# Hybrid attention and product-key expert block: the experts' gathers and per-token dots replaced by two dense sweeps over all experts

## The chip, the cores and the metric

The kernel runs on one core of one Trainium2 chip. The metric is device time in microseconds (us) from launch to the last output, here the median of 3 runs.

## What is computed

Two layers (D = 1024) over 512 latent and 256 context tokens, all in float32. Each layer: modulated RMSNorm, one input projection, four head groups (latent attention, windowed, neighbourhood, retention), an output projection with a gated residual; then another modulated RMSNorm and the expert stage. The last layer makes outputs for the 512 latent tokens only. The expert stage, cut to what matters:

```python
q = (xb @ wq).reshape(tb, 8, 2, 128)                       # 8 heads
s1 = einsum("thd,nd->thn", q[:, :, 0], sub_k1)             # 128 keys a side
s2 = einsum("thd,nd->thn", q[:, :, 1], sub_k2)
v1, i1 = top_k(s1, 16); v2, i2 = top_k(s2, 16)
top_s, pos = top_k(v1[..., :, None] + v2[..., None, :], 16)  # over 256 candidates
eid = i1 * 128 + i2 at pos                                 # 8 x 16 of 16384 experts a token
gate = softmax(top_s)
a = einsum("td,tkd->tk", xb, expert_u[eid])
w = gelu(a) * gate
out = einsum("tk,tkd->td", w, expert_v[eid])
```

Tokens are handled in tiles of 128: 6 tiles in layer 0 (2 of context, 4 latent), 4 in layer 1, so 10 tile bodies and 1280 token rows in all. Each row uses 128 experts out of 16384.

## The kernel before, in words

The kernel is written engine by engine, with semaphores between them. In each layer come, in this order: norm and transposes, the input projection in chunks of 512 columns (`rows_chunk`, line 500), three attentions, retention, the output projection (line 500 again, with `yT`), a residual and the second norm (lines 1672, 1674, 1491, 1492), and the expert stage.

The expert stage goes tile by tile (`tile_body`). POOL gathers for each of the 128 slots (head, rank) one row of 2048 floats (U and V side by side, tensor `uv`) for each of the 128 tokens: one indirect DMA of 1 MB (line 1946) into a ring of 9. DVE dots U with the token (line 1814), ACT makes gelu of the 128 values (line 1375), DVE multiplies by the gate (line 1821) and spreads two slots' weights on diagonals of 64 x 64 (line 1825), and TensorE adds diagonal times V to PSUM with four matmuls on quarters of the array (lines 972 to 975), which run side by side. The queries (`query`, line 909) and key scores (line 920) of the first tiles are cut in pieces between these, the top-16 choice (`choose_keys`, `choose_pairs`, lines 1684 to 1718) lies between DVE's dots one tile ahead, and 8 of the next layer's row blocks (line 955, the list `AHEAD`) run in the last tile of layer 0.

The input weights go through `wring`, three slots of 1 MB, filled by SP's queue in order (`send`).

```python
v.tensor_tensor_reduce(uvr[:, slot, 0:D], h2[:, t, :], uvr[:, slot, 0:D], 1.0, 0.0, ALU.mult, ALU.add,
                       adot[:, s_:s_ + 1]).then_inc(S("dot"), 1)
g.indirect_dma_start(uvr[:, slot, :], None, a["uv"],
                     bass.IndirectOffsetOnAxis(ap=istages[i % 2][:, s:s + 1], axis=0)).then_inc(S(f"uv{slot}"), 16)
```

Of the kernel before, what the change touches and what calls it, by code (L numbers as in the profile page):

```python
# [9 lines left out]
F32 = mybir.dt.float32  # L10
U32 = mybir.dt.uint32
# [39 lines left out]
FIRST_GROUP = (CT, TILES - CT)  # L51
HEADS_UPFRONT = 2
HEAD_PAIRS = TOPK // 2
BLOCKS_A_PAIR = 3
CHOOSE_AT = 5
REST_PAIRS = 52
LAST_TABLES_AT = 8
NEXT_TABLES_AT, NEXT_SCALE_AT = 4, 12
AHEAD_TILES = TILES - 1
AHEAD = [("rkv", t) for t in range(AHEAD_TILES)] + [("gate", t) for t in range(CT, AHEAD_TILES)]  # L60
AHEAD_AT = 26
AHEAD_BLOCKS = 2
UVRING = 9
DGRING = 8
BATCH = 2
# [21 lines left out]
def constants():  # L87
# [13 lines left out]
    def rope(dim):  # L101
# [14 lines left out]
        "c_iota": np.tile(np.arange(TOPK, dtype=np.float32), (P, 1)),  # L116
# [40 lines left out]
def first_layer_counts():  # L157

    c = {}
    for value, names in (  # L160
        (TILES, "c0 c0r c1 c1r c4 c4e c5 c5d c5e ckn ckr cks kd qe qt rke rkt sqe sqt u vme vmm "
                "gr gv oc inner osq pfb rg rm ro ry rye ryt xa xf"),
        (PH * TILES, "ge gx"),
        (PH * TILES // 2, "istg0 istg1"),
# [26 lines left out]
def ring_at(layer, i, s):  # L191

    n = SLOTS * (i + TILES * layer) + s
    return n % UVRING, 16 * (n // UVRING + 1), (n - UVRING) // BATCH + 1


def groups(layer):

    tiles = list(range((0, CT)[layer], TILES))
    return tiles[:FIRST_GROUP[layer]], tiles[FIRST_GROUP[layer]:]  # L200


def query_done(n_, j):

    if n_:
        return next(q for q in range(REST_PAIRS) if KD * 2 * PH * (q + 1) // REST_PAIRS >= KD * (j + 1))
    return (KD * (j + 1) - 1 - 2 * KD * HEADS_UPFRONT) // BLOCKS_A_PAIR


def keys_at(n_, j):  # L210
    return query_done(n_, j) + 2


def scores_at(n_, j):
    return query_done(n_, j) + 5


def chosen_at(h):
    return scores_at(0, 2 * h + 1) + 2


def later_cols(n_, j):

    return P if n_ == 0 and j < 2 * HEADS_UPFRONT else 0


def made_late(layer):

    return list(range(AHEAD_TILES if layer else 0, TILES))


def next_norm_at(t):
    return NEXT_SCALE_AT + 1 + 2 * t


def ahead_done_at(n):
    return AHEAD_AT + KD * (n + 1) // AHEAD_BLOCKS


def rows_early(layer):  # L240

    return 3 if groups(layer)[1] else TILES - CT
# [17 lines left out]
def build(nc, a, out):  # L260
    ctx = ExitStack()
    with ctx:
# [26 lines left out]
        iota = sb("iota", [P, TOPK])  # L289
# [54 lines left out]

        uvr = view(0, [UVRING, 2 * D])
        qTb = view(72 * K, [2, NLAT]); stage = view(76 * K, [2, NLAT])
        nrow = view(72 * K, [2, D]); spill = view(72 * K, [2, CH])
        scn = view(80 * K, [2, 2, NKEYS])
        tk = view(82 * K, [2, NKEYS]); cand = view(83 * K, [TOPK, TOPK]); cand2 = view(84 * K, [TOPK * TOPK])
        oh = view(85 * K, [TOPK, TOPK]); v12 = view(86 * K, [2, TOPK]); i12 = view(86 * K + 32, [2, TOPK], U32)  # L350
        i12f = view(86 * K + 64, [2, TOPK]); pos = view(86 * K + 96, [TOPK], U32); pab = view(86 * K + 112, [2, TOPK], U32)
        pabf = view(86 * K + 144, [2, TOPK]); sel = view(86 * K + 176, [2, TOPK]); gs = view(86 * K + 208, [2, PH])

        mod_late = (yT[:, 6, 0:CH], yT[:, 7, 0:CH])
# [1645 lines left out]
```

## Time and profile before

| what | value |
|---|---|
| runs | 4795.84 us median (4794.54 to 4800.92) |
| span of the profiled execution | 4791.6 us |
| time around the span, against the median | 4.2 us |
| TensorE busy / weight loads | 3206.0 / 1258.0 us |
| DVE busy | 3126.9 us |
| POOL busy | 1501.8 us |
| ACT busy | 901.6 us |
| moved by DMA | 1502.98 MB |

The profiled execution's own time is its span and what lies around it; no separate time of it is listed, so its span plus the 4.2 us is taken to stand for the median. A busy TensorE need not be one at its peak: each float32 matmul of the program is two instructions in the trace, and the four quarter matmuls count together as one busy stretch.

### The profile page before, as it was taken

Reading aid. Unit: us, or ns where it says so; the run is one execution under the profiler, and the core shown is the slowest. Engines: PE = TensorE matmul, PEld = TensorE weight load, DVE = VectorE, ACT = ScalarE, POOL = GpSimd, SP = SyncE. Lnnn points to the kernel's source line nnn. Section 1 sums busy time; section 2 is a strip of 40 time slices with the busy share of each in tenths; the row PEclk is TensorE's granted clock in tenths of the full one; section 3 lists DMA queues with packets and bytes.
Section 4 is the critical chain, followed back from the end, with each engine's and each line's share of the span. In section 5 each row is a group of like instructions: output and inputs, shape, how many; then the busy total and the mean of one; then the engine's idle time right before and its main releaser. Section 6 shows DMA issues by size and latency. Waiting matters only on the chain.

```text
span 4791.6 us, 48940 instructions
## 1 busy us (share of the span) xinstructions
PE 3206.0 (67%) x16288; PEld 1258.0 (26%) x16288; DVE 3126.9 (65%) x8345; ACT 901.6 (19%) x2458; POOL 1501.8 (31%) x1376
## 2 busy tenths in 40 slices
PE   6889888755885544555555677897896555555555
PEld 2455454321331111111111223555432111111111
DVE  1241344787777878778778862514487777877886
ACT  1341321111111111111112111422111111111211
POOL 0000010444433444444443430001144444444443
PEclk8989889877998788767776888887998777776777
DMA  4242303999999999999999991011699999999998
GB/s 146 90 151 70 128 27 135 414 405 411 415 418 405 413 415 403 420 414 405 418 415 389 401 416 41 12 53 54 230 401 392 409 415 418 403 416 416 400 417 347
DMA packets 295132, 1502.98 MB, mean 314 GB/s; under 512 B 25600, under 2 KB 85376, under 8 KB 131040
## 3 DMA queue, kind: packets, MB, share of 16 engines
q0 software_dynamic: 185888, 1347.13, 68.4%
q1 hardware_dynamic: 77504, 121.14, 7.4%
q10 hardware_dynamic: 31488, 31.60, 1.9%
q8 instruction: 128, 2.10, 0.2%
q14 instruction: 124, 1.02, 0.1%
HBM read 1487.11 MB, written 12.66 MB: 313 GB/s over the span
## 4 chain that ended last, share of the span: by engine, by line
DVE 39%; PE 29%; DMA 19%; issue 7%; ACT 4%; POOL 1%; DVEq 1%; SPq 0%; ACTq 0%; POOLq 0%
DMA X<-in_uv_dram,X 17%; DVE X L1814 16%; PE ps L500 8%; PE ps L972 6%; PE ps L683 2%; DVE X L1825 2%; PE ps L724 2%; ACT X L1375 2%; DVE X L1715 1%; DVE X L1713 1%; DVE X L1716 1%; PE ps L695 1%; DVE X L1821 1%; POOL X L1946 1%; PE ps L751 1%
## 5 line engine op out<-in xcount | busy, mean ns | idle before, releaser
L972 PE MATMUL ps<-X 64*64 64x512 f32 x2560 | 1642.0, 775 | 1334.2 <-DVE X L1825 1323.3
L1946 POOL DMA_INDIRECT X<-in_uv_dram,X x1280 | 1425.8, 1114 | 2138.4 <-PE ps L975 1661.3
L1814 DVE CUSTOM_DVE_ANT_0 X<-yT,X 128x1024 f32<-128x1024 f32 x1280 | 1531.9, 1223 | 326.7 <-DMA X<-in_uv_dram,X 283.6
L973 PE MATMUL ps<-X 64*64 64x512 f32 x2560 | 1642.1, 775 | 0.0
L975 PE MATMUL ps<-X 64*64 64x512 f32 x2560 | 1642.0, 775 | 0.0
L974 PE MATMUL ps<-X 64*64 64x512 f32 x2560 | 1642.0, 775 | 0.0
L972 PEld LDWEIGHTS ps<-X 64*64 64x64 f32 x2560 | 359.5, 163 | 2536.4 <-DVE X L1825 1858.3
L1375 ACT ACTIVATE X<-X 128x1 f32<-128x1 f32 x1280 | 258.1, 203 | 2333.5 <-DVE X L1814 2264.2
L975 PEld LDWEIGHTS ps<-X 64*64 64x64 f32 x2560 | 359.9, 163 | 0.0
L973 PEld LDWEIGHTS ps<-X 64*64 64x64 f32 x2560 | 359.8, 163 | 0.0
L974 PEld LDWEIGHTS ps<-X 64*64 64x64 f32 x2560 | 359.5, 163 | 0.0
L909 PE MATMUL ps<-hT,wring 128*128 128x512 f32 (+3 forms) x768 | 300.6, 531 | 0.0
L500 PE MATMUL ps<-wring,hT 128*128 128x512 f32 (+2 forms) x608 | 248.6, 569 | 2.0 <-ACT X L1233 0.8
L1825 DVE TENSOR_TENSOR X<-wukv,X 128x128 f32<-128x128 f32 x640 | 187.6, 293 | 68.0 <-DVE X L1821 2.8
L1821 DVE TENSOR_TENSOR X<-X 128x2 f32<-128x2 f32 x640 | 103.2, 161 | 185.4 <-ACT X L1375 171.9
L1916 POOL TENSOR_TENSOR X<-X 128x256 f32<-128x256 f32 x32 | 23.2, 726 | 569.5 <-DVE att L1566 559.8
L1562 DVE TENSOR_REDUCE att<-ps 128x1 f32<-128x512 f32 (+3 forms) x120 | 87.1, 726 | 168.9 <-PE ps L683 166.6
L909 PEld LDWEIGHTS ps<-hT,wring 128*128 128x128 f32 x768 | 139.5, 202 | 147.6 <-issue 134.8
L683 PE MATMUL ps<-X 64*128 64x256 f32 (+3 forms) x464 | 163.9, 488 | 11.5 <-ACT X L1187 8.0
L500 PE MATMUL ps<-wring,yT 128*128 128x512 f32 x320 | 144.4, 613 | 8.7 <-DVE X L1672 3.8
L500 PEld LDWEIGHTS ps<-wring,hT 128*128 128x128 f32 x608 | 113.0, 191 | 131.9 <-issue 130.3
L695 PE MATMUL ps<-ident,X 128*128 128x128 f32 x512 | 97.6, 324 | 58.3 <-ACT X L1194 58.3
(274 smaller groups left out, 3485.8 us busy)
## 6 DMA issues: line engine op xcount, KB each, us to landing
wring<-in_ada_w_dram SPq DMA_DIRECT2D x48, 1024.0 KB
wring<-in_w_in_dram SPq DMA_DIRECT2D x28, 1024.0 KB
wring<-in_peer_wq_dram SPq DMA_DIRECT2D x24, 1024.0 KB
X<-in_uv_dram,X POOLq DMA_INDIRECT x1280
wring<-in_w_out_dram SPq DMA_DIRECT2D x8, 1024.0 KB
X<-scores ACTq DMA_DIRECT2D x64, 128.0 KB
X<-mods ACTq DMA_DIRECT2D x15, 512.0 KB, 6.6
scores<-X ACTq DMA_DIRECT2D x16, 256.0 KB
```

What stands on the lines that cost most here:

```text
L500: m = pe.matmul(ps[:, t, c0:CH], hT_or_y[0][:, k, t * P:(t + 1) * P], wring[:, g % WRING, kk, c0:CH], start=(k == 0), stop=(k == KD - 1))
L683: m = pe.matmul(ps[:, 2 * (i % 2) + at // 512, at % 512:at % 512 + c], q, k[:, first + done:first + done + c], start=True, stop=True)
L909: m = pe.matmul(ps[:, 4 + j % 2, at:N], by_columns(wq[0])[:, k, j % 2 * P:(j % 2 + 1) * P], hT[:, k, c0 + at:c0 + N], start=(k == 0), stop ...
L972: pe.matmul(ps[0:HD, h, :], dg(slice(0, HD), s), v0[0:HD], **ends)
L973: pe.matmul(ps[HD:P, 2 + h, :], dg(slice(HD, P), s), v0[HD:P], **ends)
L974: pe.matmul(ps[HD:P, h, :], dg(slice(0, HD), s + 1), v1[0:HD], **ends)
L975: m = pe.matmul(ps[0:HD, 2 + h, :], dg(slice(HD, P), s + 1), v1[HD:P], **ends)
L1375: nc.scalar.activation(agel[:, s:s + 1], adot[:, s:s + 1], ACT.Gelu).then_inc(S("gel"), 1)
L1814: v.tensor_tensor_reduce(uvr[:, slot, 0:D], h2[:, t, :], uvr[:, slot, 0:D], 1.0, 0.0, ALU.mult, ALU.add, adot[:, s_:s_ + 1]).then_inc(S("d ...
L1821: v.tensor_tensor(adot[:, both], agel[:, both], gstage[:, both], ALU.mult).then_inc(S("wt"), 1)
L1825: v.tensor_tensor(dgs[:, s_ % DGRING:s_ % DGRING + BATCH, :], ident2.unsqueeze(1).to_broadcast([P, BATCH, HD]), adot[:, both].unsqueeze(2) ...
L1946: g.indirect_dma_start(uvr[:, slot, :], None, a["uv"], bass.IndirectOffsetOnAxis(ap=istages[i % 2][:, s:s + 1], axis=0)).then_inc(S(f"uv{s ...
```

## The change

The expert stage no longer gathers. U is laid out transposed by the host (`ut`, blocks of 128 experts that share the first key), V in its own order (`v`). In each layer:

1. Norm of all tiles, then all 16 queries for all the layer's tokens at once (`query`), and key scores for all tiles. DVE chooses tile 0 meanwhile and the next two tiles (one in layer 1) after it.
2. First sweep, 128 blocks `b`: TensorE multiplies each block of U by all tokens, 8 products for 512 columns and in layer 0 another 8 for 256. ACT takes gelu of the whole 128 x tokens block and writes it to DRAM (`gel_d`).
3. Between the blocks (from block 24 to 119 in layer 0, 26 to 117 in layer 1) `gate_batch` makes the dense gates, 8 tokens at a time: DVE builds two one-hot matrices per token by comparison with `iota_all` (`one_hots`), POOL scales one by the gate, and one 128 x 128 x 128 matmul per token gives the token's gates over 128 x 128 experts. ACT moves them to a stage (`gate_out`), which goes to DRAM (`gate_d`).
4. Second sweep: in chunks of 8 blocks gelu values and gates come back, DVE multiplies them (`weigh`), and TensorE multiplies them by V into PSUM, 2 products of 512 columns for each tile and block. PSUM holds at most 4 tiles, so layer 0 goes through V twice, 3 tiles each time (`v_groups`); layer 1 once.

The row blocks of layer 1 that ran in layer 0's last tile (`AHEAD`) are again made in layer 1, and so are its first norm and transposes. The core of the diff:

```diff
-                for i in range(TILES - lo):
-                    gathers(i)
+                for b in range(batches(L)):
+                    i, k0 = b // (P // TB), TB * (b % (P // TB))
+                    if k0 == 0:
+                        g.wait_ge(S("tt"), B("tt", L) + i + 1)
+                    g.wait_ge(S("oe"), B("oe", L) + b + 1)
+                    r = one[:, b % 2, 0]
+                    g.tensor_tensor(r, r, turned(i)[:, 2, k0:k0 + TB].unsqueeze(2).to_broadcast([P, TB, P]), ALU.mult).then_inc(S("o1"), 1)
...
+TB = 8
+CB = 8
+FIRST_BATCH_AT, LAST_BATCH_AT = (24, 26), (119, 117)
+def v_groups(layer):
+    return ((0, 3), (3, 6)) if layer == 0 else ((0, 4),)
...
+                def by_halves(bank, w, k, start, stop):
+                    for at in range(0, N, CH):
+                        m = pe.matmul(ps[:, bank + at // CH, 0:min(CH, N - at)], w, hT[:, k, c0 + at:c0 + min(N, at + CH)], start=start, stop=stop)
+                    return m
...
+                def gate_batch(g):
+                    pe.wait_ge(S("o1"), B("o1", L) + g + 1)
+                    pe.wait_ge(S("o2"), B("o2", L) + g + 1)
+                    for u in (2 * g, 2 * g + 1):
+                        if u >= 2:
+                            pe.wait_ge(S("gv"), B("gv", L) + u - 1)
+                        for q in range(4):
+                            k = 4 * (u % 2) + q
+                            m = pe.matmul(ps[:, 4 + u % 2, q * P:(q + 1) * P], one[:, g % 2, 1, k, :], one[:, g % 2, 0, k, :], start=True, stop=True)
+                        m.then_inc(S("gu"), 1)
+
+                g, turned_ = 0, 0
+                for b in range(NKEYS):
+                    slot, landed = u_at(L, b // 2)
+                    if b % 2 == 0:
+                        pe.wait_ge(S(f"u{slot}"), landed)
+                    if b >= 2:
+                        pe.wait_ge(S("gl"), B("gl", L) + b - 1)
+                    for k in range(KD):
+                        m = by_halves(2 * (b % 2), u_ring[:, slot, b % 2, k * P:(k + 1) * P], k, k == 0, k == KD - 1)
+                    m.then_inc(S("ub"), 1)
...
+                def product(gi, b, j):
+                    a0, a1 = v_groups(L)[gi]
+                    slot, _ = v_at(L, NPAIRS * gi + b // 2)
+                    set_, _ = chunk_at(L, NCHUNK * gi + b // CB)
+                    w, _ = w_chunk(set_, (a1 - a0) * P)
+                    for h in range(2):
+                        m = pe.matmul(ps[:, 2 * j + h, :], w[:, b % CB, j * P:(j + 1) * P], v_slot(slot)[:, b % 2, h * CH:(h + 1) * CH],
+                                      start=(b == 0), stop=(b == NKEYS - 1))
+                    return m
...
+                def gelu(b):
+                    act.wait_ge(S("ub"), B("ub", L) + b + 1)
+                    if b >= GELS:
+                        act.wait_ge(S(f"gs{b % GELS}"), B(f"gs{b % GELS}", L) + 16 * (b // GELS))
+                    p0 = 2 * (b % 2)
+                    nc.scalar.activation(gel[:, b % GELS, 0:N], ps[:, p0:p0 + 2, :].rearrange("p a b -> p (a b)")[:, 0:N], ACT.Gelu).then_inc(S("gl"), 1)
+                    act.wait_ge(S("gl"), B("gl", L) + b + 1)
+                    act.dma_start(gel_d[L][b], gel[:, b % GELS, 0:N]).then_inc(S(f"gs{b % GELS}"), 16)
...
+                def one_hots(g):
+                    i, k0 = g // (P // TB), TB * (g % (P // TB))
+                    v.wait_ge(S("tt"), B("tt", L) + i + 1)
+                    if g >= 2:
+                        v.wait_ge(S("gu"), B("gu", L) + 2 * (g - 1))
+                    for w, done in ((0, "oe"), (1, "o2")):
+                        v.tensor_tensor(one[:, g % 2, w], iota_all[:, :].unsqueeze(1).to_broadcast([P, TB, P]),
+                                        turned(i)[:, w, k0:k0 + TB].unsqueeze(2).to_broadcast([P, TB, P]), ALU.is_equal).then_inc(S(done), 1)
...
+                def weigh(m):
+                    a0, a1 = v_groups(L)[m // NCHUNK]
+                    set_, landed = chunk_at(L, m)
+                    w, gt = w_chunk(set_, (a1 - a0) * P)
+                    v.wait_ge(S(f"wc{set_}"), landed)
+                    for b in range(CB):
+                        w_ = w[:, b, :].rearrange("p (s t) -> p s t", t=TSUB)
+                        v.tensor_tensor(w_, w_, gt[:, :, b * TSUB:(b + 1) * TSUB], ALU.mult).then_inc(S("wm"), 1)
```

On SP's queue the U blocks come in pairs of 1 MB into three slots, the V blocks in pairs of 1 MB into six; a chunk of gelu values and gates (`load_chunk(m)`) is asked for once the chunk two before it has been used up.

How the work stands on TensorE's queue in layer 0, right after the output projection, before (line 343 and on):

```order
L500 MATMUL ps<-wring,yT 128x512 x72
L863 MATMUL ps<-ident,yT 128x128 x8
L870 MATMUL ps<-hT,wring 128x128 x16
L878 MATMUL ps<-keysT,X 128x128 x2
L863 MATMUL ps<-ident,yT 128x128 x16
L870 MATMUL ps<-hT,wring 128x128 x16
```

and in the changed kernel (L880 are the transposes of the norm's rows, L893 the products of `by_halves`):

```order
L522 MATMUL ps<-wring,yT 128x512 x72
L880 MATMUL ps<-ident,yT 128x128 x48
L893 MATMUL ps<-hT,wring 128x512
L893 MATMUL ps<-hT,wring 128x256
L893 MATMUL ps<-hT,wring 128x512
```

The queries of one tile that stood there are now all tiles' norm transposes, and then queries over all 768 columns. The rows of the kernels' first 342 groups on TensorE, up to this place, are the same.

At the start of layer 0's second sweep in the changed kernel, the last U products and the first V products (L977 is `product`; a row of x36 is three pairs of blocks for 3 tiles, `yT` and `hT` now hold the V slots):

```order
L893 MATMUL ps<-hT,X 128x512
L893 MATMUL ps<-hT,X 128x256
L977 MATMUL ps<-yT,X 128x512 x36
L977 MATMUL ps<-hT,X 128x512 x36
L977 MATMUL ps<-yT,X 128x512 x36
```

Nothing else stands between them on that queue; before, this stage was single 64x512 products of lines 972 to 975.

## Rows read from the trace of the kernel before

**Rows 1.** Page, part 2: DMA share in tenths and GB/s in 40 slices
```profile
DMA  4242303999999999999999991011699999999998
GB/s 146 90 151 70 128 27 135 414 405 411 415 418 405 413 415 403 420 414 405 418 415 389 401 416 41 12 53 54 230 401 392 409 415 418 403 416 416 400 417 347
```

**Rows 2.** Page, part 5: line, engine, operation, count | busy us, mean ns | idle before
```profile
L972 PE MATMUL ps<-X 64*64 64x512 f32 x2560 | 1642.0, 775 | 1334.2 <-DVE X L1825 1323.3
L1814 DVE CUSTOM_DVE_ANT_0 X<-yT,X 128x1024 f32<-128x1024 f32 x1280 | 1531.9, 1223 | 326.7 <-DMA X<-in_uv_dram,X 283.6
```

**Rows 3.** Stretches: PE, PEld, DVE, ACT, POOL busy, PEclk (granted clock), DMA share, GB/s
```profile
735.90:797.80 61.90, 61.90 (x145) 27.41 (x145) 24.51 (x33) 5.91 (x13) 0.00 (x0) 1.00 0.32 108
...
712.00:795.00 83.00, 81.69 (x192) 36.17 (x191) 25.12 (x36) 9.54 (x25) 6.26 (x6) 0.98 0.25 83
0.00:798.00 798.00, 688.36 (x2808) 365.41 (x2809) 240.67 (x618) 201.35 (x481) 41.24 (x53) 0.90 0.29 100
```

**Rows 4.** Timeline of TensorE, layer 0, around the output projection's end: start us, us, count
```profile
735.89 62.07 PE L500 MATMUL ps<-wring,yT 128*128 128x512 f32 x144 [0.71 <-ACT yT L1277]
797.80 1.04 PE L863 MATMUL ps<-ident,yT 128*128 128x128 f32 x8
801.98 3.81 PE L870 MATMUL ps<-hT,wring 128*128 128x128 f32 x32 [3.15 <-ACT hT L1288]
```

**Rows 5.** Timeline of TensorE, layer 0, input projection by columns
```profile
447.73 7.03 PE L761 MATMUL ps<-hT,wring 128*128 128x512 f32 x16
454.60 3.62 PE L763 MATMUL ps<-hT,wring 128*128 128x256 f32 x16
458.05 7.03 PE L761 MATMUL ps<-hT,wring 128*128 128x512 f32 x16
```

**Rows 6.** Groups of TensorE by line and form: 128-column products; weight loads
```profile
L909 PE MATMUL ps<-hT,wring 128*128 128x128 f32 x64 | 9.6, 319 | 0.0
...
L500 PEld LDWEIGHTS ps<-wring,yT 128*128 128x128 f32 x320 | 62.5, 197 | 88.4 <-issue 80.4 <-DVE X L1649 4.2 <-DVE X L1672 2.0
```

**Rows 7.** Timeline of DVE, layer 0: first norm's last tiles; last residual
```profile
71.92 1.23 DVE L1492 TENSOR_TENSOR X<-X,yT 128x1024 f32<-128x1024 f32 x1
...
74.57 1.22 DVE L1492 TENSOR_TENSOR X<-X,yT 128x1024 f32<-128x1024 f32 x1
...
798.73 0.69 DVE L1674 TENSOR_TENSOR xs<-xs,X 128x512 f32<-128x512 f32 x1
```

**Rows 8.** Timeline of TensorE at the ends of stages
```profile
78.93 9.33 PE L585 MATMUL ps<-hT,wkr 128*32 128x512 f32 x16 [1.11 <-ACT hT L1103]
...
2882.04 0.81 PE L975 MATMUL ps<-X 64*64 64x512 f32 x1
...
2898.01 9.49 PE L585 MATMUL ps<-hT,wkr 128*32 128x512 f32 x16 [1.11 <-ACT hT L1103]
...
3396.66 1.04 PE L863 MATMUL ps<-ident,yT 128*128 128x128 f32 x8
...
4776.95 1.06 PE L975 MATMUL ps<-X 64*64 64x512 f32 x1
```

**Rows 9.** Timeline of DVE: layer 0's last residual, layer 1's first norm
```profile
2887.94 1.22 DVE L1790 TENSOR_TENSOR xs<-xs,X 128x1024 f32<-128x1024 f32 x1
2892.11 0.17 DVE L1488 RECIPROCAL stat<-stat 128x1 f32<-128x1 f32 x1 [2.95 <-ACT stat L1074]
```

**Rows 10.** Timeline of DVE: first and last operation of one head's choice
```profile
807.01 0.49 DVE L1684 MAX8 X<-X 128x8 f32<-128x128 f32 x2
...
816.49 0.42 DVE L1716 TENSOR_REDUCE X<-X 128x16 f32<-128x256 f32 x1
```

**Rows 11.** Page, part 3: queue, packets, MB, share of 16 engines' span
```profile
q1 hardware_dynamic: 77504, 121.14, 7.4%
q10 hardware_dynamic: 31488, 31.60, 1.9%
```

**Rows 12.** Groups of POOL by line and form
```profile
L1925 POOL TENSOR_TENSOR X<-X 128x512 f32<-128x512 f32 x10 | 13.0, 1308 | 99.3 <-ACT X L1261 80.6 <-ACT X L1258 18.7
```

More of the change, by code:

```diff
@@ L50 @@
 MLA_SCALE = float(MLA_QK) ** -0.5
[L51 to L65, printed above, removed]
+NPAIRS = NKEYS // 2
+USLOTS, VSLOTS, GELS = 3, 6, 4
+TB = 8
+TSUB = 32
+CB = 8
+NCHUNK = NKEYS // CB
+CHOSEN_AHEAD = (3, 2)
+FIRST_BATCH_AT, LAST_BATCH_AT = (24, 26), (119, 117)
+EXP_AT = ((3, 16, 29), (3, 22))
 def col_starts():
@@ L188, in first_layer_counts, with u_at, v_at, chunk_at @@
     return c
[L191 to L242, printed above, removed]
+def v_groups(layer):
+    return ((0, 3), (3, 6)) if layer == 0 else ((0, 4),)
+def u_at(layer, u):
+    n = u + NPAIRS * layer
+    return n % USLOTS, 16 * (n // USLOTS + 1)
+def v_at(layer, p):
+    slot = p % VSLOTS
+    before = len(range(slot, NPAIRS * len(v_groups(0)), VSLOTS)) if layer else 0
+    return slot, 16 * (before + p // VSLOTS + 1)
+def chunk_at(layer, m):
+    n = m + NCHUNK * len(v_groups(0)) * layer
+    return n % 2, 32 * (n // 2 + 1)
+def batches(layer):
+    return (TILES - (CT if layer else 0)) * P // TB
+def batch_at(layer, g):
+    return FIRST_BATCH_AT[layer] + g * (LAST_BATCH_AT[layer] - FIRST_BATCH_AT[layer]) // (batches(layer) - 1)
+def exp_batch(layer, i):
+    return P // TB * (i - CHOSEN_AHEAD[layer] + 1)
 def att_base(kind, layer):
@@ L569, in norm_transposes @@
                 def norm_transposes(tag, tiles, rows):
-                    for i, t in list(enumerate(tiles))[AHEAD_TILES if L else 0:]:
+                    for i, t in enumerate(tiles):
                         pe.wait_ge(S("n_h"), nb_(tag, L) + i + 1)
@@ L853, in _ @@
                 hT_or_y[0] = hT
-                first, rest = groups(L)
-                early = rows_early(L)
                 def turn_row(i):
@@ L1099, in norm @@
                 def norm(tag, tiles):
-                    for i, t in list(enumerate(tiles))[AHEAD_TILES if L else 0:]:
+                    for i, t in enumerate(tiles):
                         act.wait_ge(S("n_ht"), nb_(tag, L) + i + 1)
@@ new lines, in _ @@
+                g, turned_, exps = 0, 0, 0
+                for b in range(NKEYS):
+                    gelu(b)
+                    if exps < len(EXP_AT[L]) and EXP_AT[L][exps] == b:
+                        exp_gates(exps)
+                        exps += 1
+                    while turned_ < len(tiles) and batch_at(L, max(0, P // TB * turned_ - 4)) - (0 if turned_ else 3) <= b:
+                        turn_out(turned_)
+                        turned_ += 1
+                    while g < batches(L) and batch_at(L, g) <= b:
+                        gate_out(2 * g)
+                        gate_out(2 * g + 1)
+                        g += 1
+                        if exps >= CHOSEN_AHEAD[L] and exps < len(tiles) and g == exp_batch(L, exps):
+                            exp_gates(exps)
+                            exps += 1
```

762 lines of the change are left out of this document (285 added, 477 removed).

## The prediction, as put on record before the changed kernel ran

> **What bounds the kernel now.** I read the page first. Its slices show two long stretches with the DMA engines full at 390 to 420 GB/s [rows 1]: the two expert stages. They last from 797.8 us [rows 4] to 2882.8 and from 3396.7 to 4778.0 [rows 8], 3466 us of 4791.6. In them 1280 gathers of 1.05 MB bring 1342 MB, which at 410 GB/s is 3273 us: the transfers set the pace. The groups say the same: DVE's dots wait for the gathers (284 us in all), TensorE idles 1334 us before its products and is led there by DVE [rows 2]. So TensorE has room, but what counts is how much time it needs for the work that the change gives it. Outside these stages TensorE is the busiest engine (688 of the first 798 us, [rows 3]), and each microsecond of it there is on the path.
>
> **What a product costs.** Outside the quarter-array form, a float32 product of 512 columns is two instructions: 144 instructions took 62.07 us without a gap, at granted clock 1.00, the upper level of 2.4 GHz [rows 3, 4], so 0.431 us each and 0.86 us a product. Eight products of 512 and eight of 256 columns repeat after 458.05 - 447.73 = 10.32 us [rows 5]. That is exactly the work of one U block in layer 0. One of 512 alone, eight times, is 6.88 us, a U block of layer 1. A product of 128 columns with new weights is 2 x 3.81/32 = 0.238 us [rows 4].
>
> **What goes.** The gathers, DVE's dots, ACT's 1280 small gelus, the diagonals, the quarter products: all 3466 us of the two stages, with the 8 row blocks of layer 1 that lay in them.
>
> **What comes, in order of TensorE's queue.** The program up to the output projection's end is unchanged: 797.8.
> 1. Norm to first query, layer 0: the last residual ends at 799.4; three tiles' norms follow at 2.65 us each and 3.1 us for transposes and copy (75.8 to 78.93) [rows 7, 8]. TensorE then starts at the lower level, 1.2 GHz: after an idle stretch 16 instructions took 9.49 us where 7.03 is usual [rows 5, 8], so +2.5. It is 813.0.
> 2. Queries: 16 x 10.32 + 96 key-score products x 0.238 = 187.9, and 1.5 until DVE has copied the last scores: 1002.4. DVE's choice of a head takes 9.9 us [rows 10], and its copies of two blocks of scores about 2.2 (512 columns are 0.69, [rows 7]), under the 23.5 of two queries: hidden.
> 3. First sweep, layer 0: 128 x 10.32 = 1321.0. Gates: 768 tokens x 0.238 = 182.8. 18 transposes at 0.13 [rows 4]: 2.3. To 2508.5.
> 4. Second sweep, layer 0: 128 blocks x 6 tiles x 2 products = 1536 x 0.86 = 1321.0, and 1.5 to start. To 3831.0. The evacuation of the first three tiles lies behind the other tiles' last eight blocks (13.8 us a tile).
> 5. To layer 1's first product: 2.6 for two DVE operations of 1.22; 2.95 for squares and root [rows 9], six norms at 2.65, 3.1: 24.6. To 3855.6.
> 6. Layer 1 up to the output projection's end: 3396.66 - 2898.01 = 498.7 [rows 8], plus the 8 returned row blocks, 64 x 0.86 = 55.0. To 4409.3.
> 7. Norm of one last tile, 1.6 + 2.65 + 3.1 = 7.4 as in 1, +2.5: 4419.2. Queries 16 x 6.88 + 64 x 0.238 + 1.5 = 126.8: 4546.0.
> 8. First sweep 128 x 6.88 = 880.6, gates 512 x 0.238 = 121.9, transposes 1.6: 5550.1.
> 9. Second sweep 1024 x 0.86 + 1.5 = 882.1: 6432.2.
> 10. End: before, 4791.6 - 4778.0 = 13.6 from the last product, of which 6.3 for a five-step evacuation (2882.85 to 2889.16, [rows 8, 9]); now 2.6: 9.9. To 6442.1.
>
> With the 4.2 us by which the median lies above the span: **6446 us**, against 4795.8. The sweeps alone are 4403 us and the gates 305; together they cost 4708 where 3466 went.
>
> **What I cost at nothing, and what covers it.** DVE: a batch of 8 tokens needs two comparisons of 128x1024 (1.22 each by the same form in [rows 7]) and half a choice at most, 7.4 us, beside 12.2 us of TensorE a batch. Before the first batch in layer 0 DVE must choose 24 heads, 24 x 9.9 + 16 x 1.1 = 255 us; TensorE gives it 188 + 21 x 10.32 = 405. In layer 1 it is 171 against 125 + 23 x 6.88 = 284. POOL's 128x1024 multiply is twice the 1.31 of a 512 one [rows 12], 2.6 us a batch, and only it and DVE wait for each other. ACT: gelu of 768 columns and two copies of 512, under 4 us a block. DMA: U comes at 1 MB per 20.6 us, a third of what the hardware queues do. In the second sweep, layer 0 needs 4.2 MB of V and 3.1 MB of weights in 8 blocks, 41.3 us; these queues moved 121 MB in 7.4% of the span, 342 GB/s, and 1 KB pieces at 347 [rows 11], so 7.3 MB takes 21 us; in layer 1 8.4 MB in 55.0 us. All in all 671 MB replace 1342.
>
> **Two rules against the rows.** Weight loads of 0.197 us lie wholly inside the 0.431 us spacing of the products [rows 4, 6]. The Trainium skill, TensorE: Matmul & The Clock Gate, section "Part 3: Packing small matmuls", says that a weight load overlaps products in flight only when they use different row groups; full-array products never do. By that rule this kernel would be far slower (a rival below); the trace speaks against it.
> The 128-column product costs 0.238 in one place and 2 x 0.150 = 0.300 in another (9.6 us for 64, [rows 6]). I take the first: it has the same shape of work, weights new each time and nothing between, at full clock. The same page, section "Back-to-back issue gap", has 81 ns for a stream of 128-column products with their weight loads where one alone spaces 56; scaled to a quarter of 0.431, that is an estimate of 0.155 an instruction, and the sum would be 6538. The rows have both values, so it only marks the upper side.
>
> **Rivals.**
> - *Granted clock falls in the long sweeps.* No stretch of the trace is dense for over 62 us. If the sweeps had the first 798 us' mean, 0.90 [rows 3], they would take 4708/0.90: 6969 us. Against: it is 1.00 wherever the engine has no gap, and 0.98 in 83 us with two small ones. Chance 0.04.
> - *Chunks of weights come late.* At the 146 GB/s of the first slice [rows 1], 7.3 MB takes 50.3 us of 41.3 and 8.4 MB 57.5 of 55.0: +9.0 x 32 and +2.5 x 16, 6774 us. Against: that slice asked for no more than it got. Chance 0.04.
> - *DVE's choice is late for the first batches.* At twice its time, 510 against 405 and 342 against 284: 6609 us. Chance 0.02.
> - *Weight loads stand bare.* 0.197 more for each load. A U block of layer 0 has 32 loads, of layer 1 16, each V product 2: (4096 + 2048 + 3072 + 2048) x 0.197 = 2219, so 8665 us. This is what the page's rule gives. Chance 0.01.
> - *The other side: a product of the sweeps is one instruction, not two.* Then the sweeps cost 2202 less, and the kernel is faster at 4244 us; the turning point is 0.54 us a product (1650 of 4403 saved). For: nothing in the names of the operands forbids it. Against: every 128x512 float32 product of the trace is two, and ut, v and the weights are float32 too. Chance 0.01.
>
> The order of instructions shows the products where the change says, so that it does something else is no case.
>
> **How the numbers follow.** The forecast has 0.88. Low side: TensorE idles 110 of the first 798 us [rows 3], and layer 1's part up to the output projection has the same waits; if most of the 55 us of returned row blocks fall into them, 6400. High side: clock 0.98 on 4708 is +96, gates at 0.300 are +79: 6621. Range 6400 to 6620; it leaves the rivals out. Faster (by over 0.2%, about what a measurement here can tell) only with the last rival: 0.01; same 0.00; slower 0.99.
>
> **What would show it.** TensorE busy over 97% in the sweeps at clock 1.00; a U block every 10.32 us (12.2 with gates) and 6.88 us; 0.86 us a V product; DMA under half busy; layer 1's V sweep ending near 6432 us. Wrong if TensorE waits for DVE or a transfer in the sweeps, if the clock is below 0.97 there, or if the gate products take 0.30.

## The result, and the profile after

| | before | changed |
|---|---|---|
| median of 4 runs | 4796.1 us (4794.5 to 4800.9) | 6418.9 us (6415.1 to 6421.4) |
| ratio, 95% interval | | 1.338 (1.336 to 1.340) |
| span of the profiled execution | 4791.6 us | 6417.4 us |
| mean granted clock of TensorE | 0.82 | 0.97 |
| predicted | | 6446 us, range 6400 to 6620 |

The kernel is a third slower, 27 us better than forecast (0.4%), and the range holds it. The page of the changed kernel, parts 1, 2 and 4 (slices are a fortieth of the span, 160 us):

```profile
PE 6210.3 (97%) x19774; PEld 3286.9 (51%) x19774; DVE 1780.8 (28%) x4745; ACT 930.9 (15%) x1509; POOL 524.6 (8%) x256
...
PE   7899999999999999999999998989999999999999
...
DVE  1323337455531110000100023234645421000001
...
PEclk9889899999999999999999999889999999999999
DMA  3323111233333335555444531002233433544442
...
PE 94%; DVE 2%; ACT 2%; issue 1%; DMA 0%; SPq 0%; ACTq 0%; DVEq 0%
```

In the row DMA no slice is above 5 where [rows 1] had full ones, and the chain that ended last is TensorE's own in 94% of its length. The bound moved from the transfers, with VectorE (DVE) close behind them (experiment 10), to TensorE. The groups of part 5 (engine, tile, shapes, count | busy, mean ns of one | idle before):

```profile
L893 PE MATMUL ps<-hT,X 128*128 128x512 f32 (+1 forms) x6144 | 2228.9, 521 | 4.7 <-issue 4.7
L893 PEld LDWEIGHTS ps<-hT,X 128*128 128x128 f32 x6144 | 1155.4, 190 | 1002.0 <-issue 954.1
L977 PE MATMUL ps<-yT,X 128*128 128x512 f32 x2616 | 1129.4, 592 | 1.6 <-ACT X L1317 1.6
L977 PE MATMUL ps<-hT,X 128*128 128x512 f32 x2504 | 1081.0, 592 | 0.0
...
L942 PE MATMUL ps<-X 128*128 128x128 f32 x2560 | 311.6, 275 | 0.0
```

L893 are the products of the first sweep with U, L977 those of the second with V, L942 those that make the gates. Each float32 product of the source is two instructions. Their durations overlap, so the mean of one (592 ns) is more than the spacing; what counts is the idle time, 6.3 us over all four groups, and the busy sum. Where DVE used to be waited for [rows 2], nothing is. The windows are the four sweeps; the first sweep is cut in two at its first gate batch and its last 28 us are left out:

```profile
core 0: us, PE busy (x) PEld busy (x) DVE busy (x) ACT busy (x) POOL busy (x), PEclk, DMA share, GB/s
1002.60:1260.00 257.40, 257.39 (x800) 151.81 (x801) 160.51 (x643) 25.71 (x31) 5.55 (x2) 1.00 0.25 86
1260.00:2470.00 1210.00, 1210.00 (x4767) 783.77 (x4766) 425.15 (x1016) 284.54 (x310) 263.92 (x94) 1.00 0.34 123
2498.00:3819.00 1321.00, 1318.66 (x3072) 583.60 (x3072) 135.53 (x262) 0.16 (x1) 0.00 (x0) 1.00 0.51 179
4529.00:5529.00 1000.00, 996.53 (x3084) 505.12 (x3084) 376.91 (x1035) 215.13 (x272) 179.66 (x64) 1.00 0.39 139
5529.00:6405.00 876.00, 875.41 (x2040) 387.71 (x2041) 83.65 (x130) 6.15 (x11) 0.00 (x0) 1.00 0.42 148
```

TensorE is busy in all but 6 of 4664 us at granted clock 1.00, the upper of the two levels (2.4 GHz), with the DMA engines busy 0.25 to 0.51 of the time. These rows answer to [rows 3]: what the densest 62 us of the old trace showed holds for 1300 us on end. The timeline of TensorE at the seams of the program (start, duration, what, idle before it):

```profile
813.11 2.50 PE L893 MATMUL ps<-hT,wring 128*128 128x512 f32 x3 [1.11 <-ACT hT L1284]
...
1002.61 2.60 PE L893 MATMUL ps<-hT,X 128*128 128x512 f32 x7 [1.16 <-issue]
...
1261.02 1.95 PE L942 MATMUL ps<-X 128*128 128x128 f32 x16
1262.80 10.49 PE L893 MATMUL ps<-hT,X 128*128 128x512 f32 x32
1273.12 1.95 PE L942 MATMUL ps<-X 128*128 128x128 f32 x16
...
2498.21 1.98 PE L977 MATMUL ps<-yT,X 128*128 128x512 f32 x4 [0.90 <-ACT X L1317]
...
3809.85 7.03 PE L977 MATMUL ps<-yT,X 128*128 128x512 f32 x16
...
3841.50 9.03 PE L607 MATMUL ps<-hT,wkr 128*32 128x512 f32 x14 [1.11 <-ACT hT L1103]
...
4401.68 2.93 PE L893 MATMUL ps<-hT,wring 128*128 128x512 f32 x3 [1.11 <-ACT hT L1284]
...
4532.37 7.94 PE L893 MATMUL ps<-hT,X 128*128 128x512 f32 x14 [3.56 <-issue]
...
5529.59 1.99 PE L977 MATMUL ps<-yT,X 128*128 128x512 f32 x4 [0.69 <-ACT X L1317]
...
6405.19 3.60 PE L977 MATMUL ps<-hT,X 128*128 128x512 f32 x8
```

From these starts every step of the forecast can be read off. A U block with its gates repeats after 1273.12 - 1261.02 = 12.10 us.

### The profile page after: what moved, and what is told of

Its sections match the earlier page's. It is cut to its first block, busy times and chain, and to the rows that moved or that the text cites. A ratio compares the mean times of both kernels' runs of the same rounds, so it can differ in the third digit from the quotient of the medians.

```text
span 6417.4 us, 49257 instructions
## 1 busy us (share of the span) xinstructions
PE 6210.3 (97%) x19774; PEld 3286.9 (51%) x19774; DVE 1780.8 (28%) x4745; ACT 930.9 (15%) x1509; POOL 524.6 (8%) x256
## 4 chain that ended last, share of the span: by engine, by line
PE 94%; DVE 2%; ACT 2%; issue 1%; DMA 0%; SPq 0%; ACTq 0%; DVEq 0%
PE ps L893 39%; PE ps L977 34%; PE ps L522 7%; PE ps L942 4%; PE ps L705 2%; PE ps L746 1%; PE ps L717 1%; PE ps L783 1%; PE ps L773 1%; PE ps L573 1%; DVE att L1495 1%; PE ps L912 1%; ACT X L1194 0%; PE ps L855 0%; PE ps L852 0%
## 5 line engine op out<-in xcount | busy, mean ns | idle before, releaser
L893 PE MATMUL ps<-hT,X 128*128 128x512 f32 (+1 forms) x6144 | 2228.9, 521 | 4.7 <-issue 4.7
L893 PEld LDWEIGHTS ps<-hT,X 128*128 128x128 f32 x6144 | 1155.4, 190 | 1002.0 <-issue 954.1
L977 PE MATMUL ps<-yT,X 128*128 128x512 f32 x2616 | 1129.4, 592 | 1.6 <-ACT X L1317 1.6
L977 PE MATMUL ps<-hT,X 128*128 128x512 f32 x2504 | 1081.0, 592 | 0.0
L977 PEld LDWEIGHTS ps<-yT,X 128*128 128x128 f32 x2616 | 496.9, 190 | 627.5 <-issue 622.6
L977 PEld LDWEIGHTS ps<-hT,X 128*128 128x128 f32 x2504 | 475.8, 190 | 598.9 <-issue 594.8
L1815 POOL TENSOR_TENSOR X<-X,yT 128x1024 f32<-128x1024 f32 x96 | 269.5, 2807 | 1743.8 <-DVE X L1685 1743.8
L1685 DVE TENSOR_TENSOR X<-iota,yT 128x1024 f32<-128x1024 f32 x192 | 229.9, 1239 | 603.5 <-PE ps L942 505.6
L942 PEld LDWEIGHTS ps<-X 128*128 128x128 f32 x2560 | 310.4, 192 | 33.9 <-issue 29.2
L942 PE MATMUL ps<-X 128*128 128x128 f32 x2560 | 311.6, 275 | 0.0
L893 PE MATMUL ps<-hT,wring 128*128 128x512 f32 (+1 forms) x768 | 284.3, 527 | 2.2 <-ACT hT L1284 2.2
L893 PEld LDWEIGHTS ps<-hT,wring 128*128 128x128 f32 x768 | 145.4, 193 | 126.5 <-issue 117.6
L705 PE MATMUL ps<-X 64*128 64x256 f32 (+3 forms) x464 | 166.6, 495 | 11.5 <-ACT X L1187 8.0
## 6 DMA issues: line engine op xcount, KB each, us to landing
X<-gate SPq DMA_DIRECT2D x32, 1536.0 KB, 12.8
```

The lines of the kernel that those rows point to most:

```text
L705: m = pe.matmul(ps[:, 2 * (i % 2) + at // 512, at % 512:at % 512 + c], q, k[:, first + done:first + done + c], start=True, stop=True)
L893: m = pe.matmul(ps[:, bank + at // CH, 0:min(CH, N - at)], w, hT[:, k, c0 + at:c0 + min(N, at + CH)], start=start, stop=stop)
L942: m = pe.matmul(ps[:, 4 + u % 2, q * P:(q + 1) * P], one[:, g % 2, 1, k, :], one[:, g % 2, 0, k, :], start=True, stop=True)
L977: m = pe.matmul(ps[:, 2 * j + h, :], w[:, b % CB, j * P:(j + 1) * P], v_slot(slot)[:, b % 2, h * CH:(h + 1) * CH], start=(b == 0), stop=(b ...
L1685: v.tensor_tensor(one[:, g % 2, w], iota_all[:, :].unsqueeze(1).to_broadcast([P, TB, P]), turned(i)[:, w, k0:k0 + TB].unsqueeze(2).to_broa ...
L1815: g.tensor_tensor(r, r, turned(i)[:, 2, k0:k0 + TB].unsqueeze(2).to_broadcast([P, TB, P]), ALU.mult).then_inc(S("o1"), 1)
```

## The experiments

The theory to test (T): TensorE's count of instructions is the time, each at its spacing, and DVE, ScalarE, GpSimd and the transfers are all hidden behind it. The rivals are that DVE is late in places (D), or that the chunks of gelu values and gates are (C; the second expectation calls it rival D too). If T holds, the price of a float32 product is what makes the change lose, and that is tested as well. Beside these runs the kernel before took 4791 to 4799 us. Each time is of a single run, except where a ratio is given. The time at which the first U block starts, before anything that these edits are about, lay between 999 and 1009 us over the runs of the changed kernel and its variants, so a difference of under 10 us between single runs is not read.

### 1. Half of the U products

```
-                    for k in range(KD):
-                        m = by_halves(2 * (b % 2), ..., k, k == 0, k == KD - 1)
+                    for k in range(KD // 2):
+                        m = by_halves(2 * (b % 2), ..., k, k == 0, k == KD // 2 - 1)
```

> Leaves out half of the first sweep: each block of U is multiplied over 4 of 8 parts of the hidden dimension (the dots are wrong), everything else stays, all transfers too. Theory T (TensorE's products are the time): 128 x 5.16 + 128 x 3.44 = 1101 us less, 5318 us; DVE's batch (7.4 us while it still chooses) is then just above TensorE's 6.95, which may give 20 us back: 5318 to 5340. Rival D (transfers or DVE set a good part of the sweeps): under half of it is gained, above 5870 us.

Measured: 5485.5 us. This is neither number: 933 us less than the changed kernel, 145 more than the upper end of T. The waits of TensorE in this kernel (what waited <- for what: us in total, times, longest), and its timeline at the first gate batch:

```profile
PE ps L942 <- POOL X L1815: 111.0, 38, 46.8
...
PE ps L977 <- DVE X L1719: 14.0, 1, 14.0
```

```profile
1175.28 3.78 PE L942 MATMUL ps<-X 128*128 128x128 f32 x16 [46.78 <-POOL X L1815]
```

The U products were the time, as T says, but with them halved the gates come late, at the first batch and 37 times after. These waits and the one for DVE are 125 of the 167 us above 5318. I put the rest down to the lower granted clock around the waits: it was 0.67 from 1127 to 1200 us, and the 16 gate instructions of the row took 3.78 us where 16 of the changed kernel take 1.95. The run also dates the first batch: it can be multiplied 176 us after the sweep starts at 999.4. In the changed kernel 25 blocks, 258 us, stand before it. The forecast's cover was thinner than it said (see below), though it held.

### 2. Second sweep without the gates' transfers

```
-                    sp.dma_start(g, gate_d[L][...]).then_inc(S(f"wc{set_}"), 16)
-                        v.tensor_tensor(w_, w_, gt[:, :, b * TSUB:(b + 1) * TSUB], ALU.mult).then_inc(S("wm"), 1)
+                        v.tensor_tensor(w_, w_, w_, ALU.mult).then_inc(S("wm"), 1)
```

> Leaves out the gates' way back: the second sweep doesn't load the gate chunks (84 MB in 1 KB pieces) and squares the gelu values instead of multiplying them by gates. Theory T: TensorE's queue is the same, 6419 us within 10. Rival D (chunks are late in places): 50 us or more are gained.

DVE multiplies the gelus with themselves instead, so the work of the sweep stays and its values don't. Measured: 6423.4 us. Moving 84 MB less (714 instead of 798), over a fifth of what that sweep reads, gives nothing: the chunks are hidden, C is out.

### 3. Every gate product twice

```
-                            m = pe.matmul(ps[:, 4 + u % 2, q * P:(q + 1) * P], one[...], one[...], start=True, stop=True)
+                            for again in range(2):
+                                m = pe.matmul(ps[:, 4 + u % 2, q * P:(q + 1) * P], one[...], one[...], start=True, stop=True)
```

> Every gate product (128 columns, 1280 of them) is issued twice. Theory T with 0.224 us for one (12.11 - 10.32 over 8, as the trace of the changed kernel has it): 1280 x 0.224 = 287 us more, 6706 us. Rival (gate products are dearer in place of the U products around them, 0.300 each, or hidden by other waits): 6800, or under 6600 us.

Measured: 6705.2 us, 1 from the number expected, which is closer than single runs agree (the first U block starts 3 us later here). A U block with its gates repeats after 13.89 us in place of 12.10. 1280 more products cost 286.3 us: 0.224 each, wholly on the path that sets the time.

### 4. V in bfloat16

V is cast while it is loaded, now on GpSimd's queue, and DVE writes the weighted gelus in bfloat16. It changes the rounding of the second sweep's operands.

```
+        v_early = yT[...][:, 0:3 * D].bitcast(mybir.dt.bfloat16)...
-                        v.tensor_tensor(w_, w_, gt[:, :, b * TSUB:(b + 1) * TSUB], ALU.mult).then_inc(S("wm"), 1)
+                        v.tensor_tensor(w[:, b, ...].bitcast(mybir.dt.bfloat16)..., w_, gt[:, :, b * TSUB:(b + 1) * TSUB], ALU.mult).then_inc(S("wm"), 1)
+                    g.dma_start(v_slot(slot), a["v"][L, ...]).then_inc(S(f"v{slot}"), 16)
```

> Second sweep with bfloat16 operands: V is cast by the DMA that loads it (now on POOL's queue, still read as 4 bytes), the weights by DVE's multiply. Theory T with the cost of a product in its float32 passes: a product falls from 0.858 to a quarter, 0.215 us, TensorE needs 330 and 220 us, and the transfers become the bound: 234 MB and 134 MB at 342 GB/s, 685 and 392 us in place of 1318 and 879: about 5300 us; at 410 GB/s 5110. Rival P (a product's time goes by its columns and fixed costs, whatever the type, or weight loads set it at 0.38 a product): no change, 6419, or 2 x 2560 x 0.19 = 973 us for the sweep, 5195 with TensorE still busy over 95% of it.

Measured: 5225.4 us, within the expectation. TensorE's timeline and its window in the middle of the new second sweep:

```profile
2621.66 7.93 PE L965 MATMUL ps<-hT,X 128*128 128x512 bf16 x36
2629.43 7.93 PE L965 MATMUL ps<-yT,X 128*128 128x512 bf16 x35
```

```profile
2500.00:3170.00 670.00, 383.90 (x1557) 167.11 (x1586) 151.96 (x281) 15.32 (x25) 92.22 (x130) 0.77 1.01 255
```

A product is one instruction now, and 36 of them start (2629.43 - 2621.66)/36 = 0.216 us apart (granted clock 1.00 over them): a quarter of the 0.858 that the float32 product takes. The Trainium skill, FP8 and Floating Point Precision, section "TensorE Precision Notes", says true float32 needs four passes through the array; the two rows agree, since the float32 product is two instructions that each take twice the 0.216. The sweep is no longer TensorE's: it is idle 43% of the window (granted clock 0.77 over it), and the DMA engines are full (share 1.01). This also rules out rival P, whose second number (5195) is close to the measured one: it wanted TensorE busy over 95% of the sweep. The two second sweeps fell from 2198 us to some 1000, and not to the 553 that 2560 products at 0.216 would take.

As a control, the changed kernel in float32 with V's loads moved to the same queue:

> Only the queue that asks for V changes, SP's to POOL's; float32 everywhere. It is the control for the runs with cast loads. Theory T: no change, 6419 within 10. Rival (the gain of the bfloat16 second sweep came from the queue): over 100 us less.

Measured: 6423.3 us. The queue is not the cause; the type is.

### 5. U in bfloat16 too

```
+        u_ring = view(0, [USLOTS, D])....bitcast(mybir.dt.bfloat16)...; hT16 = view(12 * K, [KD, TOK // 2])....bitcast(mybir.dt.bfloat16)...
-                        m = by_halves(2 * (b % 2), u_ring[...], k, k == 0, k == KD - 1)
+                        m = by_halves(2 * (b % 2), u_ring[...], k, k == 0, k == KD - 1, hT16)
+                        g.dma_start(u_ring[:, slot, :, :], a["ut"][L, ...]).then_inc(S(f"u{slot}"), 16)
```

> The first sweep in bfloat16 too: U is cast by its loads on POOL's queue, the hidden rows have a bfloat16 copy; gates stay float32. Theory T: TensorE's first sweeps fall from 1496 and 997 to 330 + 172 and 220 + 115, and DVE becomes the bound: 16 heads' choice x 10.1, 96 batches x 2.45, 24 more choices = 640 + 20 in layer 0, 80 + 157 + 160 + 15 in layer 1: 5225 - 836 - 585 = 3804 us. Rival (loads cast on POOL's queue come too late between its gate products, or ACT's gelus bind): 4100 us or more. Under 4796 in any case if TensorE's float32 passes were what the change paid for.

U's loads move to GpSimd's queue with this, and ScalarE makes a second copy of the hidden rows; neither was tried alone. Measured: 4093.6 us, 290 above the number expected and at the edge of the rival's (4100 or more), and 698 us below the kernel before (4791). So the float32 products are what the change paid for. The waits of TensorE:

```profile
PE ps L959 <- DVE X L1702: 400.9, 24, 33.4
...
PE ps L924 <- POOL X L1811: 272.5, 42, 64.5
```

L1702 is DVE's multiplication of gelus by gates, which itself waits 858 us for the chunks; L1811 is GpSimd's product for a gate batch. With most of TensorE's work gone, both hidden costs that the forecast named as rivals come out.

### 6. Gelus and gates stored in bfloat16

The two intermediates in DRAM and their tiles get the type bfloat16 (`gel_d`, `gate_d`, `gel`, `g_stage`, `w_chunk`).

> As both_bf16, and gelu values and gates are kept in bfloat16 in DRAM: 8 blocks of layer 0's second sweep read 5.8 MB in place of 7.3, in pieces of half the length. If the second sweep goes by bytes read, it falls from about 1003 to 797 us: some 205 under both_bf16, 3600 us. If it goes by the number of pieces (768 and 512 bytes now), it stays within 50 us of both_bf16.

Measured: 4060.9 us: almost nothing for 168 MB fewer (630 to 462). I read this at first as a sign that the number of pieces counts, since it is the same. The sweeps, read from the starts of the first and last products of each, say otherwise:

| us | first sweep, layer 0 | second, layer 0 | first, layer 1 | second, layer 1 |
|---|---|---|---|---|
| both in bfloat16 (5) | 834 | 621 | 558 | 352 |
| stored in bfloat16 (6) | 894 | 553 | 599 | 289 |
| larger pieces (7) | 899 | 481 | 605 | 261 |
| both, later gates (8) | 902 | 478 | 604 | 263 |
| tokens innermost (9) | 807 | 477 | 546 | 261 |

The second sweeps fell by 131 us; the first ones rose by 101. Both of my alternatives named the second sweep alone. The groups of ScalarE in experiments 5 and 6 show the other side: its copy of a gate unit (4 tokens' gates) out of PSUM, the same 512 values a partition, took 2.4 times as long with a 2-byte output.

```profile
L1312 ACT ACTIVATE X<-ps 128x512 f32<-128x512 f32 x160 | 160.3, 1078 | 220.1 <-PE ps L924 220.1
```

```profile
L1312 ACT ACTIVATE X<-ps 128x512 bf16<-128x512 f32 x160 | 374.7, 2593 | 162.9 <-PE ps L924 144.2
```

### 7. Larger pieces, or a third set of one-hots

> both_bf16_stored with chunks of 16 blocks instead of 8, so the gates' pieces are 1,024 bytes and half as many; gelu's pieces (768 and 1,024 bytes) and all bytes as before. Theory N (the second sweep waits for its transfers, and the number of pieces on the chunks' queue is part of their time): in the stretch of 600 us in the middle of layer 0's second sweep that queue took 30.5% of the DMA engines, 183 us, some 60% of its pieces are gates: half of them gone is worth 40 to 60 us there, less in layer 1: 3970 to 4020 against 4061. Rival V (V itself, read as 4-byte values and written as 2-byte ones, holds 59.5% of the engines there and sets the pace whatever the chunks do): 4050 to 4070.

> both_bf16_stored with three sets of one-hot matrices instead of two, nothing else. TensorE waited 270 us for GpSimd's product of a gate batch, 42 times, in the first sweeps. Theory B (DVE is slow only because it alternates: a choice of 10.1 us, then two one-hots of 1.1 that wait for TensorE to free one of two sets): a third set takes away the alternation, and DVE's own work from the first batch on, 24 choices x 10.1 + 96 batches x 2.2 = 453 us in layer 0 against the 717 us taken, sets the end: 100 to 260 us less, 3800 to 3960. Rival D (DVE's own work, with the waits inside its chains, already sets the pace): 4040 to 4065.

```
-CB = 8
+CB = 16
```

```
-        one = view(60 * K, [2, 2, TB, P]); g_first = view(76 * K, ...)
+        one = view(60 * K, [3, 2, TB, P]); g_first = view(84 * K, ...)
```

Measured: 3979.2 us with larger pieces (81.7 less, inside N's range), 4076.8 with three sets (no gain). At the same bytes, layer 0's second sweep is 72 us shorter (40 to 60 expected), as theory N says. The edit halves the gates' pieces, but it also asks for twice as much ahead at a time, and no run separates the two. Theory B falls: the first sweep of layer 0 took 894 us with three sets as with two, so the alternation of DVE was not it.

### 8. The two together, with the first gate batch at block 60

```
-FIRST_BATCH_AT, LAST_BATCH_AT = (24, 26), (119, 117)
-EXP_AT = ((3, 16, 29), (3, 22))
+FIRST_BATCH_AT, LAST_BATCH_AT = (60, 26), (119, 117)
+EXP_AT = ((5, 36, 60), (3, 22))
```

> both changes together, chunks of 16 blocks and three sets of one-hots, and in layer 0 the first gate batch at block 60 instead of 24 with ScalarE's exponentials at blocks 5, 36 and 60 instead of 3, 16 and 29, so that neither ScalarE nor TensorE stands still for DVE's choices in the first 175 us of the sweep. If theories N and B both hold and add up: 3700 to 3850, ratio to the kernel before 0.77 to 0.80. If only the order matters: the 65 us that TensorE waits for the first batch and the 44 for the exponential come off where DVE was not the bound, so at most 110: 3950 to 4000. If DVE's chain sets the pace in any case: within 20 of 4061.

Measured: 3980.0 us (3973 to 3993), ratio to before 0.830 (0.828 to 0.832), the same as with larger pieces alone. In layer 0's first sweep TensorE's long waits went (the longest for GpSimd fell from 64 to 17.5 us, the one of 44 for the exponential to 0.7). The sweep is no shorter for it. Its windows, with larger pieces alone and in this run:

```profile
1006.60:1905.70 899.10, 586.99 (x3603) 422.44 (x3604) 617.58 (x1654) 563.58 (x344) 316.48 (x163) 0.84 0.44 104
```

```profile
1009.30:1911.40 902.10, 638.70 (x3603) 458.00 (x3604) 621.31 (x1653) 567.85 (x344) 316.82 (x163) 0.81 0.44 104
```

TensorE is idle 49 us less, and busy 52 us longer with the same 3603 instructions, at a mean granted clock of 0.81 in place of 0.84. The start order was not the bound either. It could be DVE's chain, as the rival says, or the slow copy; the next run tells.

### 9. The copy with the tokens innermost

```
-g_stage[r % 2][:, :, at:at + 4].rearrange("p i t -> p t i"), ps[:, 4 + u % 2, :].rearrange("p (t i) -> p t i", i=P),
+g_stage[r % 2][:, :, at:at + 4], ps[:, 4 + u % 2, :].rearrange("p (t i) -> p i t", i=P),
```

> the kernel of run spread, with one edit: ScalarE's copy of a gate unit (4 tokens x 128) into the 2-byte staging tile walks the 4 tokens innermost, so that it writes runs of 8 bytes instead of single 2-byte values 64 bytes apart. With 4-byte staging this copy took 1.08 us, with 2-byte staging 2.59, and the first sweep of layer 0 grew from 834 to 894 us, layer 1's from 558 to 599. Theory S (the scattered 2-byte write makes the copy slow, and the copy holds TensorE through its two banks): the copy falls to 0.9 to 1.6 us and the two first sweeps by 60 and 40 us or more: 3820 to 3890 against 3980. Rival D (the sweep goes by DVE's chain and GpSimd; the copy is slow but beside it): the copy is faster, the time within 20 of 3980. Rival O (the copy's time goes by the values read out of order in PSUM): it stays at 2.6 us or grows, and so does the time.

Measured: 3819.6 us (3818.7 to 3824.6), ratio to before 0.796 (0.795 to 0.797). The group of ScalarE, and one of DVE:

```profile
L1312 ACT ACTIVATE X<-ps 128x512 bf16<-128x512 f32 x160 | 95.1, 597 | 212.0 <-PE ps L924 211.7
```

```profile
L1668 DVE TENSOR_TENSOR X<-iota,X 128x1024 f32<-128x1024 f32 x128 | 239.7, 1939 | 16.7 <-PE ps L924 16.7
```

The same values out of the same banks take 0.60 us instead of 2.59: theory S holds, and O falls. The two first sweeps give 95 and 58 us of the 165 between the two profiled executions; another 8 lie before the first sweep, which started at 1009.3 and at 1001.7, and have nothing to do with the copy. Now DVE's chain is the bound of the first sweep: in layer 0 it is busy 483.9 of the 520 us from 1180 to 1700 and hardly waits, while TensorE waits 203 us for the gates' chain in that sweep and 290 in both layers.

### 10. The kernel before, gathering U's rows alone

```
-                        g.indirect_dma_start(uvr[:, slot, :], None, a["uv"],
+                        g.indirect_dma_start(uvr[:, slot, 0:D], None, a["uv"],
```

> The kernel before with gathers of the U half of each row only (4 KB in place of 8); the diagonals multiply what is left of the U row, so V is left out of the result. Theory G (before, the gathers' bytes set the pace): the expert stages fall from 3466 us until DVE stops them: DVE is busy 3127 us in all, some 2700 in the stages, so about 2850 to 3000 us, total 4180 to 4330. Rival (gathers were bound by the number of their descriptors or by POOL, or by DVE's chain with its waits already): total 4600 to 4800.

The products then multiply U's row in place of V's. Measured: 4474.0 us, between both expectations. Windows of the kernel before, and of this one, in the same stretch of the expert stage:

```profile
1000.00:2000.00 1000.00, 607.46 (x3412) 180.95 (x3414) 782.50 (x2101) 154.90 (x469) 418.42 (x374) 0.83 1.01 411
```

```profile
1000.00:2000.00 1000.00, 633.51 (x3760) 187.09 (x3752) 860.47 (x2347) 172.53 (x521) 478.25 (x421) 0.84 0.71 239
```

With half the bytes the DMA engines have room (0.71) and the chain that ended last is DVE's (58%). So the transfers did set the pace before, as the forecast read it, but DVE's chain of dots stood only some 320 us behind them. So halving the gathers alone gives no more than that; the change leaves gathers and dots behind together, and pays with TensorE. The run also bounds a comparison that was not made: the kernel before with its rows in bfloat16 would move half the gathered bytes as well, and by this run that is worth some 320 us to it.

## Why the prediction was right, step by step

All numbers are starts in the timeline above; "forecast" is the prediction's own step.

1. *First query*: 813.11, forecast 813.0. That it fits this well is luck. The output projection ended at 800.3 and not at 797.8, although the program up to there is unchanged (granted clock 0.88 over it, 0.90 before). The way from there to the query took 12.8 us and not 15.2, because the slow products for which 2.5 us were counted come behind its start.
2. *Queries*: first U block at 1002.61, forecast 1002.4. The slow start lies in here (granted clock 0.91 over the first 17 us); the smaller price of the key scores (see 3) makes up for it.
3. *First sweep, layer 0*: 1495.6 us to the first V product, forecast 1506.1 and 1.5. The block is 10.32 as taken; the gates were mis-sized: 12.10 - 10.32 = 1.78 us for 8 products, 0.223 each, where I took 0.238 from [rows 4]: I divided the duration of 32 instructions by 32, and it holds the tail of the last one too. 768 x 0.015 = 11.5, nearly all of the difference. Experiment 3 confirms 0.224. The other value that was weighed, 0.300, is out; so is the estimate of 0.155 us an instruction that I scaled from the Trainium skill, TensorE: Matmul & The Clock Gate, section "Back-to-back issue gap": it is 0.112 here, 4% above a quarter of the 0.429 of 512 columns.
4. *Second sweep, layer 0*: 2498.2 to 3816.9, 1318.7 us, forecast 1321.0: 0.8585 a product.
5. *To layer 1's first product*: 24.6, forecast 24.6.
6. and 7. *Layer 1 to the first query*: 560.2, forecast 563.6, of which 2.5 are again the slow start that comes behind the query: the first 32 instructions of the queries took 16.6 us where 13.9 is usual. *Queries*: 130.7, forecast 126.8, by that and by a wait of 3.56 us before the first U block where 1.5 was taken.
8. and 9. *Layer 1's sweeps*: 997.2 and 879.2, forecast 1005.6 and 880.6; again the gates, 512 x 0.015 = 7.7.
10. *End*: 8.6 after the last product, forecast 9.9; outside the span 1.5 instead of 4.2. Wherever the record has both for one execution, its time lies 1.8 to 2.0 us above its span, so the 4.2 held a difference between executions.

Together this is 27 us below the forecast, of which the gates are 19. The mechanism was right; the gate product is the term that was mis-sized.

**What was costed at nothing.** Transfers: right (experiment 2), though the DMA engines were busy 0.51 of the time in layer 0's second sweep and not under half. That U asks for a third of what the hardware queues do was a slip: 1.05 MB in 20.6 us are 51 GB/s, a seventh of 342. DVE: right in the outcome, wrong in the account. I set 255 us of DVE's work against 405 of TensorE's from the first query on, a margin of 150. But only the choices of tile 0 can be made during the queries, and its last head needs the last scores. What follows them took 176 us in experiment 1 against 258 us of blocks: a margin of 82. (The forecast counted 21 blocks before the first batch; there are 25.) In the changed kernel itself DVE even waits for ScalarE, which issues the exponentials behind its 17th gelu:

```profile
DVE X L1665 <- ACT X L1304: 37.5, 1, 37.5
...
DVE X L1685 <- ACT yT L1309: 19.2, 1, 19.2
```

These waits come about because TensorE is slow, through the order of ScalarE's work, and cost nothing. A margin read from such a trace is too small, and the one that I counted from work alone was too large; only the run with TensorE's share halved measured it.

**The rivals.** Clock: 1.00 in all sweeps, out. Chunks late and DVE late: out here, but they are what bounds the versions in bfloat16 (experiments 4 to 9). Bare weight loads: out; the 11,264 loads of 0.190 us in the sweeps are hidden, since TensorE's groups L893 and L977 are idle 6.3 us in all. The rule of the Trainium skill (TensorE: Matmul & The Clock Gate, "Part 3: Packing small matmuls") that loads overlap products in flight only in other row groups, by which a full-array load never would, doesn't hold for this stream; the same section names a background weight buffer as another way to load ahead, and that would fit, though no run here tests it. The other side, one instruction a product: out for float32. In bfloat16 a product is one instruction, but of 0.216 us and not of the 0.43 that the rival took, so its 4244 us is not what experiments 5 (4094) and 9 (3820) test.

## What to carry to other kernels

Before trading transfers for dense products, price the product in the type in which it would run: here some 700 MB less to move (1503 to 798) cost 4691 us of sweeps in float32 (steps 3, 4, 8 and 9), where the whole expert stages took 3466 before. With both sweeps' operands in bfloat16 the kernel is 15% faster than the one before (4094 us), and with the intermediates stored in bfloat16, larger pieces and the faster copy 20% (0.796). This is no like-for-like comparison of the two schemes, since the kernel before stayed in float32 and was never run with bfloat16 rows. A forecast for a saturated engine is a count times a spacing, and it can be good to half a per cent. Read the spacing from starts, and not by dividing a duration by a count. What the saturated engine covers has to be measured with that engine relieved. The waits that it causes hide how near the next bounds are, and each of them (transfers, gates, a copy's write pattern) shows only when the one before is gone.

## What the runs showed of the hardware that I had not expected

- ScalarE's copy of 128x512 values from PSUM, the same permutation written in three ways: 4-byte values 128 bytes apart took 1.08 us (experiment 5), 2-byte values 64 bytes apart 2.59 (6), runs of four 2-byte values 0.60 (9). In the last case the values were read 512 bytes apart in PSUM, and nothing is seen of a cost of that. The Trainium skill, SBUF — State Buffer, section "Door 1: The DMA port swizzle", speaks of 16-byte lines of SBUF with a penalty for each access that crosses to a new one. That the 8-byte runs are fastest agrees; that scattered 2-byte values take 2.4 times as long as scattered 4-byte ones it doesn't tell.
- DVE's comparison of 128x1024 takes 1.22 us alone and up to 2.92 beside GpSimd's product of 2.8 us. For the group of the last rows of experiment 9 the mean is 1.94, where it was 1.22 in the changed kernel and none of the group took over 1.23. The Trainium skill, Trainium Architecture — The Big Picture, section "What this means for kernel authors", calls the port that the two share an exclusive lock. The changed kernel's first batch agrees: a comparison that started at 1233.94 under a product that ended at 1235.78 ended at 1236.86, 1.08 us behind it.
- The time that a hardware queue's pieces took went with their length and their number. From 1900 to 2500 us, in layer 0's second sweep, a mean piece of 634, 918 and 1226 bytes (experiments 6, larger pieces of 7, and 5) took 37, 49 and 60 ns of an engine (share x 16 x 600 / packets). An estimate from these three is 12 ns a piece and 39 a KB. V's pieces, cast on the way, took 170 ns for 4 KB read and 2 KB written, and 59% of the engines (experiment 6), so V would be next.
